# Staging the start of a hybrid encoder block: the order of the first loads, the weight buffers and the engine of the transition powers

## The diff under test

The parameter loads move from SyncE's queue to ScalarE's and GpSimd's, so that SyncE issues x of the first group, the weights and x of the second group in one run. Four more weight buffers are laid in a region that is free at the time, and no weight load waits. The first normalisation stands ahead of the parameter work on ScalarE and VectorE, and the parameter work is spread between the scalings of the weights. The transition coefficients and the powers are computed on GpSimd. `bbar` is computed during the second group; the sixteen halves of `to_states` are moved back, so that thirteen stand in the projection, one behind `from_states(0)` and two in the scan. The cast of the mask moves to the attention. `settled()` waits for all earlier work of the engine.

```diff
@@ -203,7 +203,8 @@
 
     pj = Area(nc, 87.5, 180.25)
     w_in_bf = pj.alloc("w_in_bf", [128, 8, 1280], BF16)
-    wst = pj.pair("wst", [128, 1280], F32) + Area(nc, 180.25, 190.25).pair("wst_", [128, 1280], F32)
+    wst = (pj.pair("wst", [128, 1280], F32) + Area(nc, 180.25, 190.25).pair("wst_", [128, 1280], F32)
+           + Area(nc, 55.5, 75.5).pair("wstu", [128, 1280], F32, 4))
     xts = pj.pair("xt", [128, D], F32, 4)
     hbs = pj.pair("hb", [128, D], BF16, 4)
     hTs = pj.pair("hT", [128, 8, 512], BF16)
...
-        v.wait_ge(const_in, 16 * 7)
+        v.wait_ge(const_in, 16 * 3)
         v.tensor_copy(out=ident[:], in_=ident_f[:]).then_inc(dve_done, dve_up("ident"))
         v.tensor_copy(out=rmat[:], in_=rmat_f[:]).then_inc(dve_done, dve_up("rmat"))
-        v.wait_ge(mask_in, 16)
-        v.tensor_copy(out=msk[:], in_=msk_f[:]).then_inc(dve_done, dve_up("msk"))
...
-        v.wait_ge(pos_in, 16)
-        ts(angb[:], angb[:], ifr[:, 0:1], None, MUL, ALU.bypass, "an")
...
-        v.wait_ge(act_done, act_at("dt"))
-        settled()
-        tt(P(P_T0), P(P_ARE), P(P_DT), MUL, "are_dt")
-        settled()
...
-        for k in (1, 2, 4, 8):
-
-            ar, ai = PW[:, 0, :, 1:k + 1], PW[:, 1, :, 1:k + 1]
-            br, bi = (PW[:, ri, :, k:k + 1].to_broadcast([128, 32, k]) for ri in range(2))
-            s0, s1, s2, s3 = (t[:, 0:32 * k].rearrange("p (q k) -> p q k", k=k) for t in pwt)
-            settled()
-            tt(s0, ar, br, MUL, "pw_a", k)
-            tt(s1, ai, bi, MUL, "pw_b", k)
-            tt(s2, ar, bi, MUL, "pw_c", k)
-            tt(s3, ai, br, MUL, "pw_d", k)
-            settled()
-            tt(PW[:, 0, :, k + 1:2 * k + 1], s0, s1, SUB, "pw_r", k)
-            tt(PW[:, 1, :, k + 1:2 * k + 1], s2, s3, ADD, "pw", 2 * k)
...
+        def positions():
+
+            v.wait_ge(pos_in, 32)
...
+        def rates():
+
+            v.wait_ge(param_in, 32)
+            v.wait_ge(act_done, act_at("dt"))
+            settled()
+            tt(P(P_T0), P(P_ARE), P(P_DT), MUL, "are_dt")
+            settled()
...
+        def first_tables():
+
+            v.wait_ge(act_done, act_at("an_h"))
+            tt(angs[1][:], angs[1][:], angs[1][:], MUL, "an_h2")
...
+        def scaled_inputs():
+
+            v.wait_ge(pool_done, pool_at("pw", 16))
+            v.wait_ge(act_done, act_at("w_in", 6))
+            after("w_in", 7)
+            v.wait_ge(b_in, 64)
+            ts(ncraw[:], ncraw[:], -1.0, None, MUL, ALU.bypass, "ncraw")
...
+        def weights_scaled(kc):
+            v.wait_ge(wst_in[kc], 16)
+            ts(w_in_bf[:, kc, :], wst[kc][:], gcol[:, 4 + kc:5 + kc], None, MUL, ALU.bypass, "w_in", kc)
+
         norm_group(0)
         odd_transposed(0, 1)
+        weights_scaled(1)
         odd_transposed(0, 3)
-        for kc in (1, 3, 5, 7):
-            v.wait_ge(wst_in[kc % 4], 16 * (kc // 4 + 1))
-            ts(w_in_bf[:, kc, :], wst[kc % 4][:], gcol[:, 4 + kc:5 + kc], None, MUL, ALU.bypass, "w_in", kc)
-        v.wait_ge(b_in, 64)
-        v.wait_ge(act_done, act_at("w_in", 6))
-        after("w_in", 7)
-        ts(ncraw[:], ncraw[:], -1.0, None, MUL, ALU.bypass, "ncraw")
-
-        def v3(ap):
-            return ap.rearrange("p (a c) -> p a c", c=16)
-
-        def bc(ap):
-            return ap.unsqueeze(2).to_broadcast([128, 32, 16])
-
-        t0, t1, t2, t3 = (v3(m[:].rearrange("p q n -> p (q n)")[:, 0:512]) for m in mm)
-        tt(t0, v3(braw[:, 0, :]), bc(P(P_CR)), MUL, "bb_a")
-        tt(t1, v3(braw[:, 1, :]), bc(P(P_CI)), MUL, "bb_b")
-        tt(t2, v3(braw[:, 1, :]), bc(P(P_CR)), MUL, "bb_c")
-        tt(t3, v3(braw[:, 0, :]), bc(P(P_CI)), MUL, "bb_d")
-        after("bb_d")
-        tt(v3(bbar[:, 0, :]), t0, t1, SUB, "bb_r")
-        tt(v3(bbar[:, 1, :]), t2, t3, ADD, "bbar")
+        weights_scaled(3)
+        positions()
+        weights_scaled(5)
+        rates()
+        weights_scaled(7)
+        first_tables()
+
+        halves = [(c, d, ri) for c in range(4) for d in range(2) for ri in range(2)]
         for g in range(8):
             if g < 7:
                 norm_group(g + 1)
             if g < NQKV_G:
                 rotated(g, 0)
                 rotated(g, 4)
-            to_states(g // 2, g % 2, 0)
+            if g == 1:
+                scaled_inputs()
+            elif g > 1:
+                to_states(*halves[2 * g - 3])
             if g < 7:
                 for j in (3, 1) if g < NQKV_G else (1, 3):
                     odd_transposed(g + 1, j)
             if g + 1 < NQKV_G:
                 next_tables(g)
-            to_states(g // 2, g % 2, 1)
+            if g:
+                to_states(*halves[2 * g - 2])
...
                 to = [Pr[1][:, k, :, :] for k in range(4)]
+            if d == 0 and 1 <= c <= 2:
+
+                to_states(3, 1, c - 1)
             if c:
                 v.wait_ge(pe_done, pe_at("y", c - 1, 7))
...
         from_states(0)
+        to_states(*halves[13])
         for c in range(4):
             chunk_scan(c, 0)
             chunk_scan(c, 1)
...
-        a.wait_ge(const_in, 16 * 7)
-        act(esink[:], esink[:], AF.Exp, "esink")
-        a.wait_ge(param_in, 16 * 4)
-        act(P(P_DT), P(P_DT), AF.Exp, "dt")
-        a.wait_ge(dve_done, dve_at("are_dt"))
...
+        for out, src in ((ident_f, ident_d), (gcol, gcol_d), (rmat_f, rmat_d)):
+            a.dma_start(out=out[:], in_=src[:, :]).then_inc(const_in, 16)
+        a.dma_start(out=P(P_DT), in_=ls_d[:, :]).then_inc(log_in, 16)
+        a.dma_start(out=P(P_ARE), in_=are_d[:, :]).then_inc(param_in, 16)
+        a.dma_start(out=P(P_AIM), in_=aim_d[:, :]).then_inc(param_in, 16)
...
+        def weights_scaled(kc):
+            a.wait_ge(const_in, 16 * 3)
+            a.wait_ge(wst_in[kc], 16)
+            act(w_in_bf[:, kc, :], wst[kc][:], AF.Copy, "w_in", kc, scale=gcol[:, 4 + kc:5 + kc])
+
         squares(0)
         even_transposed(0, 0)
+        weights_scaled(0)
         even_transposed(0, 2)
-        for kc in (0, 2, 4, 6):
-            a.wait_ge(wst_in[kc % 4], 16 * (kc // 4 + 1))
-            act(w_in_bf[:, kc, :], wst[kc % 4][:], AF.Copy, "w_in", kc, scale=gcol[:, 4 + kc:5 + kc])
+        weights_scaled(2)
+        a.wait_ge(late_in, 16 * 3)
+        act(esink[:], esink[:], AF.Exp, "esink")
+        a.wait_ge(log_in, 16)
+        act(P(P_DT), P(P_DT), AF.Exp, "dt")
+        a.wait_ge(dve_done, dve_at("are_dt"))
+        act(P(P_ER), P(P_T0), AF.Exp, "er")
+        weights_scaled(4)
+        a.wait_ge(dve_done, dve_at("an_r"))
+        act(angs[0][:], angb[:], AF.Sin, "an_s", scale=6.283185)
+        act(angs[1][:], angb[:], AF.Sin, "an_h", scale=3.141592)
+        weights_scaled(6)
+        a.wait_ge(dve_done, dve_at("ang2"))
+        act(P(P_S), P(P_T1), AF.Sin, "sin")
+        act(P(P_T2), P(P_T1), AF.Sin, "half_sin", scale=0.5)
         squares(1)
...
+        g.dma_start(out=ifr[:], in_=ifr_d[:, :]).then_inc(pos_in, 16)
+        g.dma_start(out=angb[:], in_=pos_d.partition_broadcast(128)).then_inc(pos_in, 16)
+        g.dma_start(out=esink[:], in_=sink_d.partition_broadcast(128)).then_inc(late_in, 16)
+        g.dma_start(out=cw[:], in_=cw_d[:, :]).then_inc(late_in, 16)
+        g.dma_start(out=cb[:], in_=cb_d[:, :]).then_inc(late_in, 16)
+        g.dma_start(out=sidx[:], in_=sidx_d.partition_broadcast(128)).then_inc(index_in, 16)
+        g.dma_start(out=msk_f[:], in_=msk_d[:, :]).then_inc(mask_in, 16)
         for i in range(2):
             g.memset(vst[i][:], 1.0).then_inc(pool_done, pool_up("vst", i))
...
+        def transition():
+
+            g.wait_ge(act_done, act_at("half_sin"))
+            g.wait_ge(dve_done, dve_at("F16"))
+            settled()
+            tt(P(P_T2), P(P_T2), P(P_T2), MUL, "half_sin2")
...
+        def powers():
+
+            g.memset(PW[:, 0, :, 0:1], 1.0).then_inc(pool_done, pool_up("pw00"))
+            g.memset(PW[:, 1, :, 0:1], 0.0).then_inc(pool_done, pool_up("pw01"))
+            g.tensor_copy(out=PW[:, 0, :, 1], in_=P(P_LR)).then_inc(pool_done, pool_up("pw10"))
+            g.tensor_copy(out=PW[:, 1, :, 1], in_=P(P_LI)).then_inc(pool_done, pool_up("pw", 1))
+            pwt = [mm[3][:, k, :] for k in range(4)]
+            for k in (1, 2, 4, 8):
+
+                ar, ai = PW[:, 0, :, 1:k + 1], PW[:, 1, :, 1:k + 1]
+                br, bi = (PW[:, ri, :, k:k + 1].to_broadcast([128, 32, k]) for ri in range(2))
+                s0, s1, s2, s3 = (t[:, 0:32 * k].rearrange("p (q k) -> p q k", k=k) for t in pwt)
+                settled()
+                tt(s0, ar, br, MUL, "pw_a", k)
+                tt(s1, ai, bi, MUL, "pw_b", k)
+                tt(s2, ar, bi, MUL, "pw_c", k)
+                tt(s3, ai, br, MUL, "pw_d", k)
+                settled()
+                tt(PW[:, 0, :, k + 1:2 * k + 1], s0, s1, SUB, "pw_r", k)
+                tt(PW[:, 1, :, k + 1:2 * k + 1], s2, s3, ADD, "pw", 2 * k)
+
+        transition()
+        powers()
...
```

(155 more changed lines are left out.)

7 lines of the change are left out of this document (removed).

## The program it belongs to

```python
for i in range(DEPTH):                       # DEPTH = 1, D_MODEL = 1024, SEQ = 4096, BATCH = 4
    h = rms_norm(x, norm_mix_g[i])
    proj = h @ w_in[i]                       # 1024 x 1280: q 512, k 128, v 128, u 512
    q, k = partial_rope(q, pos), partial_rope(k, pos)
    attn = window_attention(q, k, v, sink[i])
    ys = s5_bidirectional(u, a_re[i], a_im[i], log_step[i], b_re[i], b_im[i], c_re[i], c_im[i], d_skip[i])
    ...
    x = x + mixed @ w_out[i]
    up = depthwise_conv(rms_norm(x, norm_ffn_g[i]) @ w_up[i], conv_w[i], conv_b[i])
    x = x + (silu(gate) * val) @ w_down[i]
return rms_norm(x, norm_final_g)

def s5_bidirectional(...):                   # per direction
    lam_bar = exp((a_re + i a_im) * exp(log_step))
    b_bar = ((lam_bar - 1) / lam) * b        # the powers of lam_bar and b_bar make the chunk matrices
    states = scan(lam_bar, u @ b_bar)
    y = y + real(states @ c)
```

## The kernel as it stood

| | us |
|---|---|
| median of 3 runs | 1157.14 (1153.28 to 1191.17) |
| the profiled execution | 1155.75, span of its slowest core 1154.2 |
| spans of the 8 cores | 1146.2 to 1154.2 |
| busy of the span: TensorE, VectorE, ScalarE, GpSimd | 910.4, 764.7, 555.2, 196.3 |
| `wst<-w_in`: 8 loads of 640.0 KB, issue to landing | 10.2 |
| `xt<-x`: 32 loads of 512.0 KB, issue to landing | 6.8 |

### Its profile

How to read it: one execution, slowest core, us unless ns; L and a number is a source line. 1 busy time by engine, 2 the same in 40 slices (tenths; PEclk the granted TensorE clock), 3 DMA queues, 4 the chain that set the end, 5 groups by cost and what they waited for, 6 DMA issues and landing times.

```text
span 1154.2 us, 18255 instructions; the slowest of 8 cores (1146.2 to 1154.2 us)
## 1 busy us (share of the span) xinstructions
PE 910.4 (79%) x5916; PEld 524.2 (45%) x5962; DVE 764.7 (66%) x1214; ACT 555.2 (48%) x957; POOL 196.3 (17%) x208
## 2 busy tenths in 40 slices
PE   0488876356765975767777679999999999799997
PEld 0244443255654753553333335555555555344443
DVE  4467766969969613227777649999999999223333
ACT  3354455554637213336677646666666666111111
POOL 0000010100102002000000024444444443100000
PEclk9989998655655556659899979999999999899999
DMA  7634435621634684013334254444444440333333
GB/s 192 199 102 139 137 109 171 106 23 45 99 73 59 121 177 107 0 56 110 110 115 142 92 68 60 57 56 56 55 56 56 55 56 1 74 107 112 110 110 110
DMA packets 70285, 106.22 MB, mean 92 GB/s; under 512 B 10064, under 2 KB 50128, under 8 KB 70192
## 3 DMA queue, kind: packets, MB, share of 16 engines
q1 hardware_dynamic: 39536, 73.71, 24.6%
q0 software_dynamic: 30656, 31.34, 14.9%
HBM read 94.40 MB, written 29.50 MB: 107 GB/s over the span
## 4 chain that ended last, share of the span: by engine, by line
PE 62%; ACT 13%; DVE 9%; issue 7%; DMA 5%; SPq 1%; POOL 1%; ACTq 0%; DVEq 0%; POOLq 0%
PE wide L668 25%; PE wide L680 13%; PE wide L522 4%; PE wide L392 4%; PE wide L600 2%; ACT PT L1128 2%; PE wide L620 2%; PE wide L403 2%; DVE x1t L708 2%; ACT hb L1128 2%; PE wide L590 2%; DVE cv L708 1%; PE psb L353 1%; ACT h2b L1128 1%; DMA xt<-x 1%
## 5 line engine op out<-in xcount | busy, mean ns | idle before, releaser
L668 PE MATMUL wide<-h2T,wub 128*128 128x412 bf16 (+1 forms) x1760 | 310.0, 339 | 8.1 <-DMA wub<-w_up 8.1
L708 DVE SCALAR_TENSOR_TENSOR cv<-wide,cw,cv 128x410 f32<-128x410 f32 (+1 forms) x440 | 282.3, 644 | 39.2 <-ACT cv L1128 14.9
L668 PEld LDWEIGHTS wide<-h2T,wub 128*128 128x128 bf16 x1760 | 171.2, 97 | 146.8 <-issue 10.6
L1128 ACT ACTIVATE cv<-wide,cb,cw 128x410 f32<-128x410 f32 (+1 forms) x220 | 152.2, 692 | 117.6 <-PE wide L668 117.5
L1489 POOL TENSOR_TENSOR actT<-cv,cv 128x410 bf16<-128x410 f32 (+1 forms) x110 | 116.0, 1055 | 175.5 <-ACT cv L1128 156.3
L680 PE MATMUL wide<-wdn,actT 128*128 128x512 bf16 x564 | 131.9, 386 | 4.6 <-POOL actT L1489 4.0
L702 DVE TENSOR_TENSOR x<-wide,x1r 128x512 f32<-128x512 f32 x32 | 22.1, 692 | 109.5 <-DMA x1r<-x_scr 69.5
L680 PEld LDWEIGHTS wide<-wdn,actT 128*128 128x128 bf16 x576 | 57.1, 99 | 74.5 <-issue 8.8
L392 PE MATMUL wide<-hT,w_in_bf 128*128 128x512 bf16 x248 | 64.3, 404 | 7.8 <-DVE rta L702 3.6
L522 PE MATMUL wide<-Pr,Wc 64*128 64x136 bf16 x512 | 60.9, 306 | 0.0
L353 PE MATMUL psb<-ident,hb 128*128 128x128 bf16 x256 | 22.0, 238 | 48.7 <-DVE hb L705 39.1
(11 more groups left out here) (172 smaller groups left out, 1384.1 us busy)
## 6 DMA issues: line engine op xcount, KB each, us to landing
xt<-x SPq DMA_DIRECT2D x32, 512.0 KB, 6.8
wub<-w_up POOLq DMA_DIRECT2D x22, 512.0 KB, 8.5
xc<-x SPq DMA_DIRECT2D x17, 512.0 KB, 4.5
x_scr<-x1t POOLq DMA_DIRECT2D x17, 512.0 KB, 5.3
x1r<-x_scr SPq DMA_DIRECT2D x16, 512.0 KB, 4.1
y<-yo SPq DMA_DIRECT2D x16, 512.0 KB, 2.9
wst<-w_in SPq DMA_DIRECT2D x8, 640.0 KB, 10.2
wdn<-w_down POOLq DMA_DIRECT2D x18, 256.0 KB, 6.3
```

Source lines behind the costliest of these rows:

```text
L668: ins = pe.matmul(pf[:, 0:n + 2], wub[(p // 2) % 2 * 2 + gv][:, k, p % 2 * 128:p % 2 * 128 + 128], h2T[:, k, 1 + t0:3 + t0 + n], start=(k ...
L708: v.scalar_tensor_tensor(out=out, in0=a, scalar=s, in1=b, op0=op0, op1=op1).then_inc(dve_done, dve_up(*key))
L1128: a.activation(out=out, in_=in_, func=func, **how).then_inc(act_done, act_up(*key))
```

## Forecast, written ahead of the run

The first 60 us were taken as bound by loads, later groups by TensorE and the ScalarE squares. 1157 - 21 (earlier root) + 4 (added half), less a little for a lower time of 1153, gave 1138 us, range 1129 to 1149.

## Measured

The kernel now needs 1.3% less time.

The changed kernel takes 1140.55 us (median of 4 runs, 1140.36 to 1143.16) against 1156.7 us before (median of 4); the ratio is 0.9873, 95% interval 0.9858 to 0.9888: 1.3% faster. One of the four runs of before, 1191.17 us, fell into a slower state of the chip and is left out of the ratio. The profiled execution took 1140.53 us; its slowest core is core 7 with 1139.0 us, where before it was core 0 with 1154.2 us.

A forecast was written before the change was run, and what follows sets the result against it.

The forecast's parts named there:

- x, eight weight tiles and the second x go out in one run: Start-up loads: after the change they are issued without a break, 9.4 MB with about 0.8 MB of parameters beside them.
- The second group's root 21 us earlier: Start-up: the root of the second token group's squares comes near 39 us instead of 60.
- 10.2 MB at 290 GB/s: Start-up loads: 9.4 MB plus about 0.8 MB of parameters take 35 us, so the second x is in near 37 us.
- The loads are late because thirteen parameter loads are issued first: Start-up, kernel before: parameter loads go ahead, so that x is issued only from 7.19 us.
- the two causes that the forecast named: Late loads: thirteen parameter loads ahead of x, and weight issues stretched over 29.84 us by the fifth's wait for a scaling.
- A fourth half ahead of the first scan product, about 3.7 us, is paid in full: Before the scan: one more half-step of the state matrices delays the first scan product and, through TensorE, the tables.
- The two halves moved into the scan: Scan: they fall where VectorE waits for the previous chunk's outputs and should be hidden.
- GpSimd has some 20 us of small operations: Start-up: GpSimd finishes them before the second group needs them; they may slow VectorE by 1 us.
- Everything behind just starts earlier: Everything after the start-up and the moved halves merely shifts earlier, with no further term in the sum.
- The strongest way to a slower kernel: Start-up: late parameters hold ScalarE's second squares and all three moved halves (11 us) are paid: 1168 us; slower: chance 0.03.
- the lower of the times before: Whole kernel: a little is taken off the sum because the lower of the undisturbed times is 1153 us.

## Review

### Why the prediction was right, and which of its terms were not

The forecast was 1138 us, range 1129 to 1149; 1140.55 us was measured, a gain of 16 us of 1157. In what follows, the root is that of the second token group's squares, which the forecast took as the end of the start-up; the times of such points are means over the eight cores unless the slowest core is named.

**The main cause of the gain** is that the loads no longer stand still behind the engines. SyncE issues its loads in order. Before, the fifth of eight weight loads needed the buffer of the first, whose scaling stood in ScalarE's program behind the parameter work and the first normalisation: the queue waited 25.0 us, nothing moved from 28.5 to 37.5 us, and the x of the second token group, last in the queue, reached its root only at 60.57 us. Shown from three sides: the kernel before with nothing but eight buffers took 1139.5 us, ratio 0.9868, as fast as the whole change at 0.9873; the changed kernel with four buffers took 1139.87 us, ratio 0.9878, as fast too, because its early normalisation lets the first scaling run at 21.88 us, before the loads in flight have run out; and with four buffers and the parameter work put back first it took 1151.99 us, ratio 0.9988, with the standstill back from 24 to 37.5 us. Each of the two parts ends the standstill, so their gains do not add.

A fourth kernel sets a limit to this. The changed kernel with its eight buffers but the parameter work put back first took 1146.6 us, ratio 0.9932: the loads thin out for no more than a few microseconds (53 and 44 GB/s from 31.5 to 34.5 us), yet it has only a little over half of the gain. Its parameters land late, beside the weights, and the engines work on them first: the root is 2.1 us late behind ScalarE's own work, and 2.5 us more are lost by the projection's end. The old kernel with eight buffers, which also does this work first, had loaded its parameters ahead of everything and lost nothing. That the late parameters make this difference is the likely reading; no run of that kernel changes them alone.

**"x, eight weight tiles and the second x go out in one run" was not so, at no cost.** The second x waited 9.7 us in the queue for the first group's x buffers (issued at 20.92 us on the slowest core, after the last weight at 11.2), but the loads in flight kept the 16 DMA engines busy over it.

**"The second group's root 21 us earlier" was over-sized: it was 17.3 us**, 60.57 to 43.25 us in the mean of the cores (15.4 on the slowest core of either execution). The sum had 10.2 MB at 290 GB/s from 2 us. The slices of the slowest core until 40.5 us hold 10.9 MB in 39 us, 280 GB/s, and two things that it left out go with that. The matrices b and c (four loads of 256 KB, 1.05 MB) were issued from 23 to 30 us, before the second x had drained, and shared the engines with it. And from 1.5 to 12 us only 203 GB/s came through with the engines busy, while the parameters went out beside x and the weights. A load of ScalarE's function table, 1.28 us between squares and root, comes on top.

**"The loads are late because thirteen parameter loads are issued first" was the first of the two causes that the forecast named, and it is worth less than it looks:** x is issued 6.1 us earlier, and the sum took the stream to start that much earlier. With the parameter loads put back first on SyncE's queue, all else as changed, the root came 2.8 us later, not 6.1 (by 12 us it had 0.93 MB, the changed kernel 2.13 MB, and both then carried about 308 GB/s), and the kernel took 1141.89 us against 1140.55, ratios 0.9890 and 0.9873 with overlapping intervals. The DMA page of the Trainium skill ("DMA: Bandwidth & Descriptors", section "Issuing engines are not separate DMA queues") says that loads started by any engine run on the same 16 engines and interleave there. This case is in line with it: moving the parameters to other queues did not take them off x's way, and 16 KB of them took 2.5 us to land when issued first and up to 19.2 us when issued beside the weights.

**"A fourth half ahead of the first scan product, about 3.7 us, is paid in full" was right.** From the projection's end to the first scan product the changed kernel needs 26.53 us, the one before 22.74. With the half moved into the idle time behind the first scan it is 22.74 again, the table on which the scan goes on comes 3.1 us earlier, and the kernel took 1137.8 us. The two halves moved into the scan did not show: from the table to the end it took 898.3 us against 899.0.

**"GpSimd has some 20 us of small operations" was right**: 21 us, from 37.84 to 58.88. Taking the powers off VectorE was not needed for the gain, as the old kernel with eight buffers, which computes them on VectorE, is as fast; no run puts the powers back alone.

**"Everything behind just starts earlier" was right behind the table (898.3 us against 899.0) and not in the projection:** from the second root to the projection's end it took 146.76 us instead of 149.39, 2.6 us that the sum did not have. They are TensorE's clock. Over the four groups in the middle, where the granted clock is 1.00 in both kernels, the two differ by 0.1 us; the gain lies in the second group (24.23 us at clock 0.91 before, 23.41 at 1.00 after) and in the last two (15.68 at 0.80 against 14.99 at 0.87; 19.38 at 0.91 against 18.18 at 0.97). The last stretch shows it within one execution of the changed kernel: five cores had the full clock and took 17.67 or 17.68 us, three had 0.91 and took 18.8 to 19.2. In the second group TensorE had stood idle for 4.39 us ahead of the lower clock, on the slowest core, and for 2.74 us ahead of the full one. Why more cores had the full clock at the end is not shown, and each kernel has one such execution: this part of the gain was not forecast, and some of it may be chance.

**The strongest way to a slower kernel, parameters so late that ScalarE reaches the second squares no sooner (1168 us), did not come about:** the last of the parameters landed at 22.7 us and ScalarE began these squares at 37.47 us on the slowest core, against 54.06 before.

**The sum came out partly by luck.** In means it is 17.3 (root) + 2.6 (clock) - 3.8 (the half ahead of the scan product) + 0.7 (behind the table) = 16.8 us, against the 21 - 4 = 17 us of the forecast, which took another 2 us off for the lower of the times before: a term 4 us too large and unseen ones of 2.6 and 0.7 us nearly cancelled.

### What to carry to other kernels

When loads are issued in order by one engine, look at that queue's own waits first: a buffer that is freed by an engine with a backlog stops every load behind it, also those that need no such buffer. Whether the wait costs anything is read from the DMA engines: here a wait of 25.0 us ran them dry and one of 17.1 us did not. One remedy was enough, either more buffers or an earlier release, and the one that moves least code (eight buffers, a few lines) brought the whole gain; the rest of the change added 3.8 us of work on the path to the scan, and without its early normalisation it gave up half of what the buffers bring. Before counting a load moved to another queue as a gain, ask what it runs beside: the bytes stay the same, and here what had been small and quick landed late.

### What the runs showed of the hardware that was not expected

A 16 KB parameter load, issued among loads of 512 and 640 KB from other queues, landed 19.2 us after its issue, 2.5 us when it went first; the queue it was issued from and what ran beside it had changed, not its size.

The cores of one execution also differ in when they reach the second root: by 5.1 us in the changed kernel (40.22 to 45.33) and 7.8 us in it with four buffers, but by 1.4 us with the parameters first (45.35 to 46.72) and 1.5 us in the kernel before with eight buffers. Late parameters alone do not explain it: with the parameter work first, and the loads as in the changed kernel, it was 2.0 us, and in the kernel before 3.2. It costs little in the end: over the runs the slowest core was 5.6 us above the mean of the eight in the changed kernel, 4.6 us with the parameters first, 5.1 us in the kernel before with eight buffers and 5.3 us in the kernel before.
